# Norm transposes of a hybrid decoder layer: from TensorE and ScalarE to transposing DMA transfers

## The chip, the cores and the metric

The kernel runs on all 8 cores of one Trainium2 chip. Every core gets one of the 8 sequences of the batch and all weights, and the cores exchange nothing. The metric is the device time of the slowest core in microseconds.

## The reference, cut to what matters

One decoder layer for 4096 tokens of width 1024. Two RMS norms feed projections; a third ends the layer.

```python
u = rmsnorm(h, norm_mix_w[l])                     # norm k = 0
proj = u @ w_in[l]                                # 1024 x 2816
# ... two head groups: a chunked recurrence (HGRN2) and sliding-window attention
h = h + mix @ w_out[l]
v = rmsnorm(h, norm_ffn_w[l])                     # norm k = 1
gate = causal_depthwise_conv(v @ w_gate[l], conv_w[l], conv_b[l])
h = h + (jax.nn.silu(gate) * (v @ w_up[l])) @ w_down[l]
return rmsnorm(h, final_norm_w)
```

Tokens lie on partitions when a norm is computed. The projections contract over the 1024 features, so the normed tile has to be turned: features on partitions, tokens in the free dimension.

## The kernel before

The sequence goes through in 8 stages `st` of T = 512 tokens, each of 4 subtiles `s` of 128 tokens. `make_plan` writes one list of pieces, and each engine's program walks that list and issues the instructions that are its own, in list order; semaphores order the engines among each other. So an engine that waits in one piece holds back all its later pieces, and that holds for SP and POOL too, which issue the DMA transfers.

A stage has these parts, in this order:

- Input projection (`f`, `g`, `aq`, `q`, `hi`, `ak`, `av`): matmuls from `uT`, the turned norm k = 0.
- Mixer: both head groups, interleaved with the down projection (`down`) of the stage before. Then `final` of the stage before on its 4 subtiles: norm, write of `out` by SP (L984). After that SP's list has `x_load` of stage st + 1 (L972), 2 MB, for stages 1 to 6; it first waits (L971) until the 4 `out` transfers of the same buffer have landed.
- Output projection (`outproj`): for each subtile 16 matmuls (`out`, L632), two residual additions on DVE (L862), then norm k = 1.
- FFN (`ffn_gen`): 22 steps of 8 gate and 8 up matmuls (L642) from `vT`, the turned norm k = 1, with the convolution and the activation on ACT, POOL and DVE. Norm k = 0 of the next stage is interleaved here: piece `norm_a` of a subtile, two steps later its `norm_b`, one step later the `norm_a` of the next subtile. `delayed(..., 6)` starts it 6 steps in.

A norm has two pieces. In `norm_a`, ACT squares the subtile (L669, its elementwise output goes into `ubf` and is overwritten), POOL makes the factor (L939, L941), DVE writes the normed subtile in bf16 into `ubf[s % 2]` (L776). In `norm_b`, TensorE transposes the 8 blocks of 128 by 128 into a PSUM bank (L517), and ACT copies the bank into `uT` or `vT` (L674). There are two buffers `ubf`, so the Square of subtile s waits until the transposes of subtile s - 2 have read theirs (`ub_free`, L668). 64 `norm_b` pieces run in all: 32 of norm k = 0 and 32 of k = 1.

Weights come as tiles of up to 512 KB (in bf16) into a ring of NW = 6 slots. POOL issues the loads, up to 6 tiles ahead. On first use a tile is read as float32 and cast by the transfer (L896); SP then waits for it and writes the bf16 tile to a scratch tensor in HBM (L979, piece `w`), and all later uses load from there (L900). A slot whose tile is being written back is not loaded again before that write has landed. First uses fall in stage 0 and, for `w_down`, in the mixer of stage 1.

Of the kernel before, what the change touches and what calls it, by code (L numbers as in the profile page):

```python
# [9 lines left out]
AF = mybir.ActivationFunctionType  # L10
# [27 lines left out]
def _tiles(specs):  # L38
# [20 lines left out]

SIGNALS = {  # L60
    "norm_a": ("sqr", "var", "rstd", "ubf"),
    "norm_b": ("tr", "uT"),
    "f": ("proj", "fA", "fC", "cb", "fD", "zs", "kx", "kt", "eb"),
    "g": ("proj", "g1", "g2", "g3", "gsil"),
    "aq": ("proj", "aq"),
    "q": ("proj", "qt"),
# [28 lines left out]
}  # L95

FREES = {
    "norm_b": ("uT",), "f": ("zs",), "g": ("gsil",), "aq": ("aq",), "q": ("qt",), "hi": ("vt",), "ak": ("ak",),
    "av": ("av",), "hg3": ("st1",), "out": ("hadd",),
}  # L100

# [172 lines left out]
    return plan, wseq  # L274


def banks_of(piece, turn):

    kind = piece[0]
    if kind == "norm_b":  # L280
        return (turn % 2,)
    if kind in ("f", "g", "aq", "q"):
        return ((("f", "g", "aq", "q").index(kind) * 4 + piece[2]) % 8,)
    if kind == "hi":
        return (piece[2],)
    if kind == "ak":
        return (4,)
    if kind == "av":
        return (5,)
    if kind == "out":  # L290
        return (2 + (2 * piece[2] + piece[3]) % 4,)
    return ()


def build_nc():
# [30 lines left out]
    bank = {}  # L326
    bank_free = {}
    held = {}
    turn = 0
    for piece in plan:  # L330
        kind, key = piece[0], piece[1:]
        for b in banks_of(piece, turn):
            bank[piece] = b
            bank_free[piece] = held.get(b)
            k = key if kind == "norm_b" else key[:-1]
            held[b] = (FREES[kind][0],) + k
        if kind == "norm_b":
            turn += 1
        elif kind == "hg1":
            bank_free[piece] = (held.get(7), held.get(6))  # L340
            held[7], held[6] = ("ktok",) + key, ("stm",) + key
        elif kind == "hg3":
            bank_free[piece] = held.get(2)
            held[2] = ("st1",) + key
        elif kind == "hg5":
            held[7] = ("t1",) + key
        elif kind == "hg7":
            held[6] = ("lnr",) + key
        elif kind == "at1":
            bank_free[piece] = (held.get(4), held.get(5))  # L350
            if key[:2] != (0, 0):
                held[4] = ("ex0",) + key
            held[5] = ("ex1",) + key
        elif kind == "at3":
            bank_free[piece] = held.get(1)
            held[1] = ("oa",) + key
        elif kind == "at5":
            bank_free[piece] = held.get(1)
            held[1] = ("mixb",) + key
        elif kind == "down":  # L360
            b = (0, 3)[key[4]]
            bank[piece] = b
            if key[3] == 0:
                bank_free[piece] = held.get(b)
            held[b] = ("dadd",) + key[:3] + (key[4],)
        elif kind == "ffn_pe":
            bank[piece] = ((2, 3), (4, 5), (6, 7))[key[1] % 3]
            bank_free[piece] = tuple(held.get(b) for b in bank[piece])
            held[bank[piece][0]], held[bank[piece][1]] = ("gb",) + key[:2], ("act",) + key[:2]
# [39 lines left out]
    with ExitStack() as es:  # L409
# [66 lines left out]
        s_w = [es.enter_context(nc.semaphore(f"d_w{i}")) for i in range(NW)]  # L476
        s_wb = [es.enter_context(nc.semaphore(f"d_wb{i}")) for i in range(NW)]
        s_o = [[es.enter_context(nc.semaphore(f"d_o{i}{s}")) for s in range(NSUB)] for i in range(2)]
        block = es.enter_context(nc.Block())

        def ev(*key):
# [11 lines left out]
        def x_here(st):  # L493
            return s_x[st % 2], 16 * (st // 2 + 1)

        def blocks(st, s):
            return [(1, 1 + s)] if st == 0 and s == 0 else [(0, s), (1, 1 + s)]

        @block.tensor
        def tensor_program(eng):  # L500
# [6 lines left out]

            for piece in plan:
                kind, key = piece[0], piece[1:]
                if kind == "norm_b":  # L510
                    k, st, s = key
                    line.wait_ge(setup["pool"], 3)
                    line.wait_ge(*ev("ubf", *key))
                    bank_wait(bank_free[piece])
                    pv = psb(bank[piece]).rearrange("p (c t) -> p c t", t=P)
                    for c in range(KC):
                        ins = eng.transpose(out=pv[:, c, :], in_=ubf[s % 2][:, c * P:(c + 1) * P], identity=ident[:])  # L517
                    ins.then_inc(sems["tr"], 1)
                elif kind in ("f", "g", "aq", "q", "ak"):
                    st, h, w = key  # L520
                    m = h % 2
                    line.wait_ge(*ev("uT", 0, st, 3))
                    line.wait_ge(*w_here(w))
                    bank_wait(bank_free[piece])
                    for kc in range(KC):
# [17 lines left out]
                elif kind == "hg1":  # L543
                    st, s = key
                    cs = slice(s * P, (s + 1) * P)
                    line.wait_ge(*ev("kt", st, 3))
                    bank_wait(bank_free[piece][0])
                    pv = psb(7).rearrange("p (c t) -> p c t", t=P)
# [57 lines left out]
                elif kind == "at5":  # L606
                    line.wait_ge(*ev("oa", *key, 1))
                    pv1 = psb(1).rearrange("p (c t) -> p c t", t=P)
                    for c in range(4):
                        ins = eng.transpose(out=pv1[:, c, :], in_=oatt[:, c * P:(c + 1) * P], identity=ident[:])  # L610
                    ins.then_inc(sems["otr"], 1)
                elif kind == "down":
                    st, nh, pair, ti, si, w = key
                    s = pair * 2 + si
                    nfc, c0 = DOWN_TILES[ti]
                    line.wait_ge(*w_here(w))
                    line.wait_ge(*ev("act", st, c0 + nfc - 1))
                    if ti == 0:
                        bank_wait(bank_free[piece])
                    for fc in range(nfc):  # L620
                        c = c0 + fc
                        ins = mm(ps[bank[piece]][:, 0:512], lhsT=actT[:, c, s * P:(s + 1) * P], rhs=wtile(w)[:, fc, :], start=(c == 0), stop=(c == NFC - 1))  # L622
                    ins.then_inc(sems["dn"], 1)
                elif kind == "out":
                    st, s, nh, w = key
                    line.wait_ge(*ev("mixa", st, s))
                    line.wait_ge(*ev("mixb", st, s))
                    bank_wait(bank_free[piece])
                    for kc in range(KC):
                        wj = w + nh * 2 + kc // 4  # L630
                        line.wait_ge(*w_here(wj))
                        ins = mm(ps[bank[piece]][:, 0:512], lhsT=mixT[:, kc, s * P:(s + 1) * P], rhs=wtile(wj)[:, kc % 4, :], start=(kc == 0), stop=(kc == KC - 1))  # L632
                    ins.then_inc(sems["ho"], 1)
                elif kind == "ffn_pe":
                    st, c, w = key
                    m = c % 2
                    line.wait_ge(*ev("uT", 1, st, 3))
                    for half, sig in enumerate(("gt", "up")):
                        line.wait_ge(*w_here(w + half))
                        bank_wait(bank_free[piece][half])  # L640
                        for kc in range(KC):
                            ins = mm(ps[bank[piece][half]][:, 0:T], lhsT=wtile(w + half)[:, kc, m * P:(m + 1) * P], rhs=vT[:, kc, :], start=(kc == 0), stop=(kc == KC - 1))  # L642
                        ins.then_inc(sems[sig], 1)

        @block.scalar
        def scalar_program(eng):
# [8 lines left out]
            for piece in plan:  # L655
                kind, key = piece[0], piece[1:]
                if kind in ("norm_a", "final"):
# [6 lines left out]
                        line.wait_ge(*x_here(st))  # L664
                    else:
                        line.wait_ge(*ev("hadd", st, s, 1))
                    if ub_free[piece] is not None:
                        line.wait_ge(*ev(*ub_free[piece]))  # L668
                    act(out=ubf[s % 2][:], in_=xt[xb][:, s, :], func=AF.Square, accum_out=stat[:, 4 * i:4 * i + 1]).then_inc(sems["fsq" if kind == "final" else "sqr"], 1)  # L669
                elif kind == "norm_b":  # L670
                    k, st, s = key
                    line.wait_ge(*ev("tr", *key))
                    pv = psb(bank[piece]).rearrange("p (c t) -> p c t", t=P)
                    act(out=(vT if k else uT)[:, :, s * P:(s + 1) * P], in_=pv, func=AF.Copy).then_inc(sems["uT"], 1)  # L674
                elif kind == "f":
                    st, h, _ = key
                    b = bank[piece]
# [283 lines left out]
        def sync_program(eng):  # L961
# [3 lines left out]
            for piece in plan:  # L965
# [7 lines left out]
                elif kind == "w":  # L973
# [3 lines left out]
                    if first_of[wseq[j]] == j:  # L977
                        line.wait_ge(*w_here(j))
                        eng.dma_start(out=scr_d[:, scr_off[wseq[j]]:scr_off[wseq[j]] + a * b], in_=wsl[j % NW][:, 0:a * b]).then_inc(s_wb[j % NW], 16)  # L979
                elif kind == "final":  # L980
                    st, s = key
                    line.wait_ge(*ev("fin", *key))
# [71 lines left out]
```

## Time and profile before

| | |
|---|---|
| median of 3 runs | 1972.38 us (1971.56 to 1976.09) |
| profiled execution, device time | 1968.55 us |
| its span, slowest core | 1967.0 us (cores 1955.7 to 1967.0) |
| PE busy | 1605.3 us, 82% |
| DVE, ACT, POOL busy | 979.5, 782.8, 620.7 us |
| mean granted TensorE clock | 0.930 |
| transposes of the norms, L517 | 512 matmuls, 46.7 us busy |
| DMA moved | 309.69 MB; queue of POOL 43.5% of the engines' span, queue of SP 8.4% |

The busy times are sums over the span of one execution. The device time is 1.55 us more than the span. One stage takes about 232 us from FFN to FFN in the steady part. The rows further down are from views of this one execution, on the slowest core; "start us" counts from the start of the span.

### The profile page before, as it was taken

The numbers are of one execution on the slowest core, as the hardware profiler recorded it, in microseconds if no ns is written. First come the engines' busy times: TensorE is split into PE (matmuls) and PEld (weight loads), VectorE is DVE, ScalarE is ACT, GpSimd is POOL, SyncE is SP. The second block draws the span as 40 slices with busy tenths as digits, with TensorE's granted clock in tenths as the row PEclk, the third lists the DMA queues.
The fourth block names the chain that finished last, engine by engine and source line by source line (L and its number), as shares of the span: only waits on it lengthen the run. The fifth ranks groups of instructions, "written<-read, shape, count | busy, mean of one in ns | idle before, by whom it ended". The sixth has DMA issues, their size and how long they took to land.

```text
span 1967.0 us, 27752 instructions; the slowest of 8 cores (1955.7 to 1967.0 us)
## 1 busy us (share of the span) xinstructions
PE 1605.3 (82%) x8534; PEld 734.2 (37%) x8534; DVE 979.5 (50%) x1526; ACT 782.8 (40%) x1313; POOL 620.7 (32%) x1238
## 2 busy tenths in 40 slices
PE   0757787779978798878978799787998879887897
PEld 0333333334433343433434344333443434343343
DVE  1354444545545465454645556454654546445452
ACT  1443334334443344433453334433444434433330
POOL 2002531135411362123611255113631236112352
PEclk9968998989999899998999989898999989998999
DMA  9634995963435544464435544355443554355346
GB/s 231 155 76 83 217 235 116 235 227 129 152 113 157 189 139 130 140 199 154 147 111 166 188 150 150 101 167 193 145 145 118 181 172 146 112 160 173 129 145 220
DMA packets 84672, 309.69 MB, mean 157 GB/s; under 512 B 9264, under 2 KB 9392, under 8 KB 84400
## 3 DMA queue, kind: packets, MB, share of 16 engines
q0 software_dynamic: 68352, 247.50, 43.5%
q1 hardware_dynamic: 16176, 60.42, 8.4%
q8 instruction: 73, 1.20, 0.2%
q14 instruction: 71, 0.58, 0.1%
HBM read 291.10 MB, written 41.94 MB: 169 GB/s over the span
## 4 chain that ended last, share of the span: by engine, by line
PE 54%; DVE 16%; issue 10%; ACT 9%; DMA 7%; POOL 4%; DVEq 1%; POOLq 0%; ACTq 0%; SPq 0%
PE ps L642 26%; PE ps L622 12%; PE ps L526 4%; PE ps L632 4%; PE ps L534 3%; DMA wsl<-w_up 3%; DVE fD L784 2%; DVE stmp L821 2%; DMA wscr<-wsl 2%; POOL stat L941 2%; PE ps L517 2%; DMA xt<-x 1%; DVE PT L840 1%; DVE ubf L776 1%; DVE fC L781 1%
## 5 line engine op out<-in xcount | busy, mean ns | idle before, releaser
L642 PE MATMUL ps<-vT,wsl 128*128 128x512 bf16 x2816 | 640.6, 388 | 34.9 <-DMA wsl<-w_up 17.4
L900 POOL DMA_DIRECT2D wsl<-wscr x439 | 238.0, 542 | 700.0 <-PE ps L622 356.0
L642 PEld LDWEIGHTS ps<-vT,wsl 128*128 128x128 bf16 x2816 | 276.5, 100 | 384.5 <-issue 81.0
L622 PE MATMUL ps<-wsl,actT 128*128 128x512 bf16 x1408 | 344.7, 391 | 35.7 <-DVE xt L856 30.8
L526 PE MATMUL ps<-uT,wsl 128*128 128x512 bf16 x1088 | 273.5, 411 | 80.2 <-DVE fA L785 64.6
L867 DVE SCALAR_TENSOR_TENSOR cA<-Gb,csts,cA 128x512 f32<-128x512 f32 x176 | 132.0, 750 | 205.4 <-POOL cA L958 205.3
L743 ACT ACTIVATE Gb<-ps 128x512 f32<-128x512 f32 x176 | 105.1, 597 | 288.4 <-PE ps L642 288.3
L622 PEld LDWEIGHTS ps<-wsl,actT 128*128 128x128 bf16 x1408 | 129.7, 100 | 206.0 <-issue 83.7
L526 PEld LDWEIGHTS ps<-uT,wsl 128*128 128x128 bf16 x1088 | 109.1, 103 | 241.9 <-issue 139.0
L669 ACT ACTIVATE ubf<-xt 128x1024 bf16<-128x1024 f32 x96 | 100.8, 1050 | 207.1 <-DVE xt L862 132.2
L776 DVE SCALAR_TENSOR_TENSOR ubf<-xt,stat,nw3s 128x1024 bf16<-128x1024 f32 x64 | 82.2, 1284 | 196.8 <-POOL stat L941 196.8
L517 PE MATMUL ps<-ident,ubf 128*128 128x128 bf16 x512 | 46.7, 245 | 127.8 <-DVE ubf L776 127.8
L958 POOL TENSOR_SCALAR cA<-Gb,csts 128x512 f32<-128x512 f32 x176 | 150.7, 856 | 0.8 <-ACT t L749 0.8
L869 DVE SCALAR_TENSOR_TENSOR cA<-Gb,csts,cA 128x512 f32<-128x512 f32 x176 | 136.7, 777 | 18.7 <-DVE cA L867 0.5
L955 POOL COPY carry<-Gb 128x2 f32<-128x2 f32 x176 | 54.8, 312 | 257.6 <-ACT Gb L743 252.2
L632 PE MATMUL ps<-wsl,mixT 128*128 128x512 bf16 x512 | 128.6, 408 | 4.5 <-DMA wsl<-wscr 4.5
L718 ACT ACTIVATE Sbf<-Sst 128x512 bf16<-128x512 f32 x64 | 40.3, 629 | 183.9 <-DVE Sst L826 183.9
L517 PEld LDWEIGHTS ps<-ident,ubf 128*128 128x128 bf16 x512 | 38.0, 110 | 146.1 <-issue 138.3
L840 DVE TENSOR_TENSOR PT<-PT,amask 128x512 bf16<-128x512 bf16 x126 | 53.5, 425 | 57.6 <-ACT PT L731 54.2
L749 ACT ACTIVATE t<-cA 128x512 f32<-128x512 f32 x88 | 55.1, 626 | 65.5 <-DVE cA L869 65.5
L939 POOL TENSOR_SCALAR stat<-stat 128x1 f32<-128x1 f32 x96 | 18.4, 191 | 195.1 <-ACT ubf L669 192.4
L749 ACT ACTIVATE rs<-cA 128x512 f32<-128x512 f32 x88 | 55.1, 627 | 61.6 <-DVE cA L869 61.5
(107 smaller groups left out, 1719.8 us busy)
## 6 DMA issues: line engine op xcount, KB each, us to landing
wsl<-wscr POOLq DMA_DIRECT2D x409, 512.0 KB, 4.3
wscr<-wsl SPq DMA_DIRECT2D x47, 512.0 KB, 11.0
xt<-x SPq DMA_DIRECT2D x8, 2048.0 KB, 8.9
out<-xt SPq DMA_DIRECT2D x32, 512.0 KB, 3.5
wsl<-wscr POOLq DMA_DIRECT2D x30, 256.0 KB, 3.6
wsl<-w_in POOLq DMA_DIRECT2D x11, 512.0 KB, 13.1
wsl<-w_gate POOLq DMA_DIRECT2D x11, 512.0 KB, 15.3
wsl<-w_up POOLq DMA_DIRECT2D x11, 512.0 KB, 16.5
```

Of the source, the lines that this page charges most:

```text
L517: ins = eng.transpose(out=pv[:, c, :], in_=ubf[s % 2][:, c * P:(c + 1) * P], identity=ident[:])
L526: ins = mm(ps[bank[piece]][:, 0:T], lhsT=wtile(w)[:, kc, m * P:(m + 1) * P], rhs=uT[:, kc, :], start=(kc == 0), stop=(kc == KC - 1))
L622: ins = mm(ps[bank[piece]][:, 0:512], lhsT=actT[:, c, s * P:(s + 1) * P], rhs=wtile(w)[:, fc, :], start=(c == 0), stop=(c == NFC - 1))
L632: ins = mm(ps[bank[piece]][:, 0:512], lhsT=mixT[:, kc, s * P:(s + 1) * P], rhs=wtile(wj)[:, kc % 4, :], start=(kc == 0), stop=(kc == KC - 1))
L642: ins = mm(ps[bank[piece][half]][:, 0:T], lhsT=wtile(w + half)[:, kc, m * P:(m + 1) * P], rhs=vT[:, kc, :], start=(kc == 0), stop=(kc == K ...
L743: act(out=Gb[c % 2][:, 2:T + 2], in_=ps[((2, 3), (4, 5), (6, 7))[c % 3][0]][:], func=AF.Copy).then_inc(sems["gb"], 1)
L749: act(out=slb[c % 2][:], in_=cA[c % 2][:], func=AF.Silu).then_inc(sems["sl"], 1)
L776: stt(out=ubf[s % 2][:], in0=xt[st % 2][:, s, :], scalar=stat[:, 4 * i + 1:4 * i + 2], in1=nw3[:, k, :], op0=ALU.mult, op1=ALU.mult).then_ ...
L867: stt(out=ca[:], in0=G[:, 1:T + 1], scalar=convw[:, c, 1:2], in1=ca[:], op0=ALU.mult, op1=ALU.add).then_inc(sems["cv1"], 1)
L869: stt(out=ca[:], in0=G[:, 0:T], scalar=convw[:, c, 0:1], in1=ca[:], op0=ALU.mult, op1=ALU.add).then_inc(sems["cv2"], 1)
L900: eng.dma_start(out=dst, in_=scr_d[:, scr_off[wseq[j]]:scr_off[wseq[j]] + a * b]).then_inc(s_w[j % NW], 16)
L958: eng.tensor_scalar(out=ca[:], in0=G[:, 2:T + 2], scalar1=convw[:, c, 2:3], scalar2=convb[:, c:c + 1], op0=ALU.mult, op1=ALU.add).then_inc ...
```

## The change

`norm_b` leaves TensorE's and ACT's programs. In its place SP issues one transposing DMA transfer per subtile, from `ubf[s % 2]` straight into `uT` or `vT`, 128 x 1024 bf16 (256 KB). Each subtile position of each norm has a semaphore of its own (`turned`). Consumers wait on it: every piece of the input projection that reads `uT` and every FFN step waits for all four subtiles. The Square of subtile s waits until the transfer of subtile s - 2 has landed. The `norm_b` pieces stay at their places in the plan, now in SP's program between its `x_load`, `w` and `final` pieces. No PSUM bank is held for them any more.

```diff
+                elif kind == "norm_b":
+                    k, st, s = key
+                    line.wait_ge(*ev("ubf", *key))
+                    if k == 0 and st > 0:
+                        line.wait_ge(*ev("proj", "av", st - 1, 0))
+                    elif st > 0:
+                        line.wait_ge(*ev("up", st - 1, NFC - 1))
+                    eng.dma_start_transpose(out=(vT if k else uT)[:, :, s * P:(s + 1) * P], in_=ubf[s % 2][:]).then_inc(s_t[k][s], 16)
...
-                if kind == "norm_b":
-                    k, st, s = key
-                    line.wait_ge(setup["pool"], 3)
-                    line.wait_ge(*ev("ubf", *key))
-                    bank_wait(bank_free[piece])
-                    pv = psb(bank[piece]).rearrange("p (c t) -> p c t", t=P)
-                    for c in range(KC):
-                        ins = eng.transpose(out=pv[:, c, :], in_=ubf[s % 2][:, c * P:(c + 1) * P], identity=ident[:])
-                    ins.then_inc(sems["tr"], 1)
-                elif kind in ("f", "g", "aq", "q", "ak"):
+                if kind in ("f", "g", "aq", "q", "ak"):
                     st, h, w = key
                     m = h % 2
-                    line.wait_ge(*ev("uT", 0, st, 3))
+                    for s in range(NSUB):
+                        line.wait_ge(*turned(0, st, s))
...
-                    line.wait_ge(*ev("uT", 1, st, 3))
+                    for s in range(NSUB):
+                        line.wait_ge(*turned(1, st, s))
...
-                    if ub_free[piece] is not None:
+                    if ub_free[piece] is not None and ub_free[piece][0] == "tr":
+                        line.wait_ge(*turned(*ub_free[piece][1:]))
+                    elif ub_free[piece] is not None:
                         line.wait_ge(*ev(*ub_free[piece]))
...
-                elif kind == "norm_b":
-                    k, st, s = key
-                    line.wait_ge(*ev("tr", *key))
-                    pv = psb(bank[piece]).rearrange("p (c t) -> p c t", t=P)
-                    act(out=(vT if k else uT)[:, :, s * P:(s + 1) * P], in_=pv, func=AF.Copy).then_inc(sems["uT"], 1)
```

## Rows read from the trace of the kernel before

**Rows 1.** Stretches: us, busy and count of PE, PEld, DVE, ACT, POOL; clock, DMA share, GB/s.

```profile
182.00:283.00 101.00, 83.61 (x382) 36.66 (x383) 47.55 (x65) 33.91 (x55) 43.69 (x93) 0.95 1.02 218
439.00:521.00 82.00, 81.12 (x384) 36.64 (x385) 48.81 (x66) 34.37 (x56) 46.86 (x93) 0.96 0.42 143
```

**Rows 2.** Chain of waits from 200 to 300 us: start us, us, what.

```profile
220.50 16.15 DMA wsl<-w_up
236.71 12.20 DMA wscr<-wsl
```

**Rows 3.** Timeline, seam of stage 2: start us, us, instruction [idle before <-releaser].

```profile
653.75 1.01 PE L517 MATMUL ps<-ident,ubf 128*128 128x128 bf16 x8 [5.00 <-DVE ubf L776]
...
654.81 0.39 SPq L972 DMA_DIRECT2D xt<-x  x1
...
659.97 1.06 ACT L669 ACTIVATE ubf<-xt 128x1024 bf16<-128x1024 f32 x1 [2.96 <-DVE xt L862]
...
667.00 2.17 POOL L900 DMA_DIRECT2D wsl<-wscr  x4
667.15 1.28 DVE L776 SCALAR_TENSOR_TENSOR ubf<-xt,stat,nw3s 128x1024 bf16<-128x1024 f32 x1 [2.39 <-POOL stat L941]
...
671.17 4.42 PE L642 MATMUL ps<-vT,wsl 128*128 128x512 bf16 x10 [1.48 <-ACT vT L674]
```

**Rows 4.** Groups by line on PE, 671 to 753 us (FFN of stage 2).

```profile
L517 PE MATMUL ps<-ident,ubf 128*128 128x128 bf16 x32 | 2.4, 219 | 0.0
```

**Rows 5.** Timeline of PE in that FFN.

```profile
705.58 0.61 PE L517 MATMUL ps<-ident,ubf 128*128 128x128 bf16 x8
706.02 10.73 PE L642 MATMUL ps<-vT,wsl 128*128 128x512 bf16 x48
...
738.96 0.61 PE L517 MATMUL ps<-ident,ubf 128*128 128x128 bf16 x8
739.40 13.98 PE L642 MATMUL ps<-vT,wsl 128*128 128x512 bf16 x64
```

**Rows 6.** The DMA issues: out<-in, issuer, count, KB each, median us from issue to landing.

```profile
out<-xt SPq DMA_DIRECT2D x32, 512.0 KB, 3.5
wsl<-wscr POOLq DMA_DIRECT2D x30, 256.0 KB, 3.6
...
wscr<-wsl SPq DMA_DIRECT2D x47, 512.0 KB, 11.0
...
csts<-cst SPq DMA_DIRECT2D x1, 119.0 KB, 2.6
```

**Rows 7.** The x loads of L972, over the whole span.

```profile
DMA to landing us min/median/max: 7.8/8.9/27.7
```

**Rows 8.** Engine busy time by stretch around the landing of the x load.

```profile
659.00:662.00 3.00, 3.00 (x22) 1.59 (x21) 0.83 (x2) 2.03 (x3) 0.57 (x2) 1.00 0.91 374
662.00:664.00 2.00, 1.17 (x9) 0.47 (x8) 1.73 (x2) 0.03 (x1) 0.17 (x1) 1.00 0.03 8
```

**Rows 9.** Timeline of SP and ACT, output projection of stage 3.

```profile
886.57 0.39 SPq L972 DMA_DIRECT2D xt<-x  x1
...
893.86 1.06 ACT L669 ACTIVATE ubf<-xt 128x1024 bf16<-128x1024 f32 x1 [4.56 <-DVE xt L862]
```

**Rows 10.** Timeline of all engines at the start of the kernel.

```profile
14.71 24.69 SPq L979 DMA_DIRECT2D wscr<-wsl  x6
...
49.49 1.28 DVE L776 SCALAR_TENSOR_TENSOR ubf<-xt,stat,nw3s 128x1024 bf16<-128x1024 f32 x1 [4.57 <-POOL stat L941]
...
53.41 20.19 PE L526 MATMUL ps<-uT,wsl 128*128 128x512 bf16 x80 [1.37 <-ACT uT L674]
```

**Rows 11.** Timelines of ACT, SP and PE in the FFN of stage 0.

```profile
236.59 1.04 ACT L669 ACTIVATE ubf<-xt 128x1024 bf16<-128x1024 f32 x1
...
278.08 0.32 SPq L979 DMA_DIRECT2D wscr<-wsl  x1
...
...
283.44 15.70 PE L526 MATMUL ps<-uT,wsl 128*128 128x512 bf16 x72
```

More of the change, by code:

```diff
@@ L61 @@
     "norm_a": ("sqr", "var", "rstd", "ubf"),
-    "norm_b": ("tr", "uT"),
-    "f": ("proj", "fA", "fC", "cb", "fD", "zs", "kx", "kt", "eb"),
+        "f": ("proj", "fA", "fC", "cb", "fD", "zs", "kx", "kt", "eb"),
     "g": ("proj", "g1", "g2", "g3", "gsil"),
@@ L97 @@
 FREES = {
-    "norm_b": ("uT",), "f": ("zs",), "g": ("gsil",), "aq": ("aq",), "q": ("qt",), "hi": ("vt",), "ak": ("ak",),
+    "f": ("zs",), "g": ("gsil",), "aq": ("aq",), "q": ("qt",), "hi": ("vt",), "ak": ("ak",),
     "av": ("av",), "hg3": ("st1",), "out": ("hadd",),
@@ L274, in make_plan, with banks_of @@
     return plan, wseq
-def banks_of(piece, turn):
+def banks_of(piece):
     kind = piece[0]
-    if kind == "norm_b":
-        return (turn % 2,)
     if kind in ("f", "g", "aq", "q"):
@@ L328, in build_nc @@
     held = {}
-    turn = 0
     for piece in plan:
         kind, key = piece[0], piece[1:]
-        for b in banks_of(piece, turn):
+        for b in banks_of(piece):
             bank[piece] = b
             bank_free[piece] = held.get(b)
[L335 to L339, printed above, removed]
+            held[b] = (FREES[kind][0],) + key[:-1]
+        if kind == "hg1":
             bank_free[piece] = (held.get(7), held.get(6))
@@ L478, in build_nc @@
         s_o = [[es.enter_context(nc.semaphore(f"d_o{i}{s}")) for s in range(NSUB)] for i in range(2)]
+        s_t = [[es.enter_context(nc.semaphore(f"d_t{k}{s}")) for s in range(NSUB)] for k in range(2)]
         block = es.enter_context(nc.Block())
@@ L494, in x_here, with turned @@
             return s_x[st % 2], 16 * (st // 2 + 1)
+        def turned(k, st, s):
+            return s_t[k][s], 16 * (st + 1)
         def blocks(st, s):
@@ L509, in tensor_program @@
                 kind, key = piece[0], piece[1:]
-                if kind == "norm_b":
-                    k, st, s = key
-                    line.wait_ge(setup["pool"], 3)
-                    line.wait_ge(*ev("ubf", *key))
-                    bank_wait(bank_free[piece])
-                    pv = psb(bank[piece]).rearrange("p (c t) -> p c t", t=P)
-                    for c in range(KC):
-                        ins = eng.transpose(out=pv[:, c, :], in_=ubf[s % 2][:, c * P:(c + 1) * P], identity=ident[:])
-                    ins.then_inc(sems["tr"], 1)
-                elif kind in ("f", "g", "aq", "q", "ak"):
+                if kind in ("f", "g", "aq", "q", "ak"):
                     st, h, w = key
                     m = h % 2
-                    line.wait_ge(*ev("uT", 0, st, 3))
+                    for s in range(NSUB):
+                        line.wait_ge(*turned(0, st, s))
                     line.wait_ge(*w_here(w))
@@ L545, in tensor_program @@
                     cs = slice(s * P, (s + 1) * P)
+                    line.wait_ge(setup["pool"], 3)
                     line.wait_ge(*ev("kt", st, 3))
```

## The prediction, made before the changed kernel was run

> **What bounds the kernel now.** I read the busy times by stretch first. In the FFN of stage 1, 82.0 us long, PE is busy 81.12 us [rows 1]: from stage 1 on the FFN is PE's, and whatever else happens in it is hidden as long as PE doesn't stop. The FFN of stage 0 takes 101 us at a DMA share of 1.02 [rows 1], and its chain of waits alternates between landings of `w_up` and write-backs to scratch [rows 2]: there DMA is the bound. The third place is the seam from output projection to FFN, once per stage. It is neither PE's nor DMA's. In its timeline [rows 3] a chain runs over three engines for each subtile: residual addition on DVE, Square on ACT, factor on POOL, normed subtile on DVE; the last `ubf` ends at 667.15 + 1.28 = 668.43 us, and the first FFN matmul starts at 671.17. Everything on this chain is paid in full.
>
> **Norm k = 0, interleaved in the FFN.** Here the change removes PE work. The 32 transposes of one FFN show 2.4 us busy and no idle time before them [rows 4], so PE never waited for them. What one `norm_b` costs PE is the distance from its start to the next matmul: 706.02 - 705.58 = 0.44 us [rows 5]. Four per FFN in stages 1 to 6 make 24 x 0.44 = 10.6 us of gain. (In stage 0 DMA sets the pace, and stage 7 has no next norm.) ACT loses its copies too, which gains nothing where PE is the bound. The new transfers are hidden in these stages: the last subtile was turned from 738.96 on and the FFN's end is at 739.40 + 13.98 = 753.38 [rows 5], 14.4 us of cover. If a transfer took longer than that, the rest would be paid.
>
> **What a transposing transfer takes.** No transfer of this kind is in the trace. From below: the smallest plain one, 119 KB, lands after 2.6 us; of 256 KB loads the median is 3.6, of 512 KB writes of `out` 3.5. From above: SP's write-backs of 512 KB, made in the crowded stages, land after 11.0 [rows 6]. In a quiet moment I take 3.5 us, as these are the rows nearest in size. For the last subtile of a seam I take 5.5: it is issued 1.4 us after POOL begins to issue four loads of 512 KB [rows 3], together as much as one x load, which lands after 8.9 [rows 7], so it should come between 3.5 and 8.9, and nearer to its own time as it is the smaller.
>
> **The end of the seam.** After the last `ubf` there were 668.43 to 671.17 = 2.74 us (transposes, copy, waits). Now there are 5.5 us and some 0.2 for issue and wait: 3.0 us more, in stages 1 to 7, 20.7 us together (2.74 against 2.8 at the lower bound: nothing; against 11.2: 8.5 each, 59).
>
> **The Square behind the x load.** This is the largest term. Two buffers `ubf` exist, so the Square of subtile 2 now waits for the landing of subtile 0's transfer. SP's list has `x_load` just ahead of it. In stage 2 SP issues the x load at 654.81, and only then, at about 655.2, the first transfer; the Square of subtile 2 starts at 659.97 [rows 3]. The x load's 2 MB keep the DMA engines 0.91 busy from 659 to 662, and then the share drops to 0.03 [rows 8]. The x loads land 7.8 us after their issue at the least, 8.9 at the median [rows 7]. Behind it I put the transfer's landing at half of its quiet time more, so at 8.7 + 1.7 = 10.4 us after the x load's issue (8.7 lies between the two). The distance from the x load's issue to that Square is 5.2 us in stage 2 and 7.3 in stage 3 [rows 9], the ends of the six stages 1 to 6, whose mean is 6.1. So the Square starts 10.4 - 6.1 = 4.3 us later, and all of the chain behind it: 6 x 4.3 = 25.7 us. Behind the waiting Square on ACT stands only the next Square. Bounds: nothing, if the first transfer is not held by the x load (655.2 + 3.5 = 658.7, before the Square); 20 - 6.1 = 14 us per stage if it takes 11.0 after a landing at 9. Stage 7 has no x load, and stage 0 none in the seam. What PE gains in the seam by not stopping for the transposes (5.00 us idle before the first [rows 3]) is worth nothing, as DVE and ACT set the pace.
>
> **Stage 0 and the start.** At the start SP has the six write-backs of the first tiles ahead of its first transfer and is done with them at 14.71 + 24.69 = 39.40 us [rows 10]. With 5.5 us in that traffic the first lands at 45, the third `ubf` is ready 3.6 us later and the fourth at 50.3, its transfer lands at 54 to 56; before, the last `ubf` ended at 50.77 and the first matmul came at 53.41 [rows 10]. I take +2 us (-1 to +13). In the FFN of stage 0 SP's list has `w` pieces up to six tiles ahead, each waiting for a landing, in front of the transfers. The transfer of subtile 0 is behind the write-back issued at 236.71, which lands 12.20 later [rows 2], at 248.9; its Square of subtile 2 ran at 236.59 [rows 11]. Holding ACT until 249 holds the copies that POOL waits for before it issues the next load: I count 3 us, and 3 for subtile 3. The last write-back is issued at 278.08 and the input projection began at 283.44 [rows 11]; the last transfer is behind that write-back and lands near 290: 6 us. Together +12 (0 to 49, four waits at the full 12.20).
>
> **Sum.** -10.6 + 20.7 + 25.7 + 2 + 12 = +49.8 us. Made on the profiled execution, 1968.55 us (span 1967.0 plus 1.55), that is 2018; the median of the runs shown lies 3.8 higher, so I predict 2022 us.
>
> **Rivals.** First, the transfers are as cheap as plain ones and don't wait for the x load: then it gets faster. In the seam the Square waits nowhere, the end of the seam costs 0.1 to 1.0 us in 7 stages (2.6 to 3.5 us each), the FFN gives 10.6, and the Square of subtile 2 is early by up to 7.3 - 5.2 us where PE's matmuls had held it (mean 0.9 in 6 stages, 5.4). That is -9 to -16, near 1960 us. It decides if the first transfer lands within 5.2 us of the x load's issue and the last within 4.1 us (2.74 - 0.2 + 10.6 / 7). For it speaks that the share is 0.03 from 662 on [rows 8]; against it the 0.91 before. The Trainium skill, "Advanced Engine Details and Errata", X-Bar Transpose (TRN2), says that transposing transfers run as fast as ordinary ones; no run here has shown one.
>
> Second, the transfers are slow, near 11.0 us, the write-back's row [rows 6]. In stage 2 the first lands at 654.81 + 7.8 + 11 = 673.6, the third `ubf` is ready at 677.2, the fourth at 682.2, its transfer lands at 693.2: 22 us per stage if transfers overlap, 35 if they go one by one (673.6, 684.6, 695.6, 706.6). Six stages 132 to 214, stage 7 13 to 27, start 13, stage 0 25 to 49, less 10.6: +172 or more, 2145 us and up to 2260. The Trainium skill, "VectorE: DVE Perf Modes", The three transpose paths, gives 1309 ns for one 128 x 128 block through DMA against 390 through TensorE; eight in a row would be an estimated 10.5 us, and by it the sum would be this rival's.
>
> Third, SP's order in stage 0 costs its upper bound, 49 instead of 12, as each ACT wait delays the next float32 load and with it the chain of [rows 2]: +87, 2059 us. Against it: a pause of ACT lets the loads in flight catch up.
>
> **Chances.** Forecast 0.62 (its own range 1995 to 2050), first rival 0.14, second 0.13, third 0.11. The range is 1980 to 2160: it leaves out the first rival and the upper half of the second. This kernel can be told from no change beyond about 0.2%, 4 us. Of the first rival 0.10 is faster by more and 0.04 within; everything else is slower, 0.86.
>
> **What would show it.** In the changed trace: no PE idle in the FFN of stages 1 to 6 and 0.4 us less around each former `norm_b` (else the cover of 14.4 us failed); in the seams of stages 1 to 6 ACT idle before the third Square, released by a transfer, some 4 us, and none in stage 7; PE idle before the first FFN matmul, released by the last transfer, 5.7 us after the last `ubf`. Landings of the transfers near 3.5 alone and 5.5 beside loads; at 8 or more the second rival stands. Stage 0 shows in its FFN's length. The forecast is wrong if the third Square doesn't wait, or if FFN steps begin to wait for weights because the transfers hold up POOL's loads.

## The result, and the profile after

The changed kernel takes 2058.6 us at the median of 3 runs against 1972.38 before: ratio 1.0421, 95% interval 1.0380 to 1.0461, 86 us slower. The profiled execution took 2054.06 us on the device with a span of 2052.5, where the forecast made on that basis was 2018. The direction was right and the time lies in the range given, but the loss is 1.7 times the +49.8 that was worked out. Some runs, one of these three among them, fell into a slower state of the chip in which cores are granted a lower clock: medians count every run, ratios only the others.

The page of the changed kernel: engine busy times, the costliest group, and two of its DMA issues (KB where known, median us from issue to landing).

```profile
PE 1554.5 (76%) x7870; PEld 700.7 (34%) x8022; DVE 979.4 (48%) x1526; ACT 720.3 (35%) x1249; POOL 626.8 (31%) x1238
...
L634 PE MATMUL ps<-vT,wsl 128*128 128x512 bf16 x2760 | 631.1, 388 | 215.6 <-DMA vT<-ubf 187.4
...
uT<-ubf SPq DMA_TRANSPOSE x32, 5.4
vT<-ubf SPq DMA_TRANSPOSE x32, 6.3
```

PE's busy time is 51 us lower (46.7 of it the transposes; the trace also lacks some matmul records), ACT's 62, and the kernel is slower all the same. PE stands idle for 187.4 us before FFN matmuls, released by a transfer into `vT`. Before, its comparable wait was 127.8 us for `ubf`, ahead of the transposes. The busy times do not show the loss; the idle column does.

The timeline of the changed kernel in the seam of stage 2, which answers to [rows 3] (start us, us, instruction, idle before it and its releaser):

```profile
686.57 0.39 SPq L961 DMA_DIRECT2D xt<-x  x1
...
687.11 19.00 SPq L976 DMA_TRANSPOSE vT<-ubf  x4
...
695.80 1.06 ACT L663 ACTIVATE ubf<-xt 128x1024 bf16<-128x1024 f32 x1 [8.74 <-DMA vT<-ubf]
...
702.89 2.18 POOL L889 DMA_DIRECT2D wsl<-wscr  x4
703.04 1.28 DVE L765 SCALAR_TENSOR_TENSOR ubf<-xt,stat,nw3s 128x1024 bf16<-128x1024 f32 x1 [2.45 <-POOL stat L930]
...
712.91 1.44 PE L634 MATMUL ps<-vT,wsl 128*128 128x512 bf16 x3 [23.98 <-DMA vT<-ubf]
```

Both forecast waits are there. The third Square waits for the first transfer, 8.74 us idle; it starts 9.2 us after the x load's issue. And from the end of the last `ubf` (703.04 + 1.28 = 704.32) to the first FFN matmul there are 8.6 us where there were 2.74.

The same execution cut at its seams. Each column is a distance between first matmuls, so what one loses another does not repeat; us, before / after.

| stretch | before | after | difference |
|---|---|---|---|
| start to input projection 0 | 53.4 | 52.5 | -0.9 |
| stage 0: input to output projection | 101.6 | 102.7 | +1.1 |
| stage 0: output projection to FFN | 27.0 | 38.7 | +11.7 |
| stage 0: FFN to input projection 1 | 101.4 | 110.9 | +9.5 |
| stages 1 to 6: input to output projection | 720.3 | 728.3 | +8.1 |
| stages 1 to 6: output projection to FFN | 187.1 | 249.6 | +62.5 |
| stages 1 to 6: FFN to input projection | 491.2 | 480.0 | -11.2 |
| stage 7, up to the FFN | 151.6 | 157.0 | +5.4 |
| the rest | 133.5 | 132.8 | -0.7 |

The differences add up, but for rounding, to the 85.5 us by which the spans differ. Six seams carry 62.5 of them, 10.4 each. Where times of stretches are given below, they are of the slowest core of one execution, unless it says otherwise. For the FFN of stage 0 that matters: over the eight cores of one execution it takes 96.6 to 101.4 us before (mean 99.1) and 102.7 to 111.0 in the changed kernel (mean 107.2).

Stage 0 by its chain of waits in the changed kernel (start us, us, what), which answers to [rows 2]:

```profile
225.62 14.87 DMA wsl<-w_up
241.03 18.70 DMA uT<-ubf
...
275.87 11.19 DMA wsl<-w_up
287.54 17.09 DMA uT<-ubf
304.87 0.58 PE ps L516
```

Where loads and write-backs alternated, transfers now stand in the chain, and they take 17 to 19 us each. In the same stage one transfer occupies SP for 9.70 us of issue, against 1.23 in quiet stretches (timeline of SP):

```profile
241.03 9.70 SPq L976 DMA_TRANSPOSE uT<-ubf  x1
...
742.81 1.23 SPq L976 DMA_TRANSPOSE uT<-ubf  x1
```

### The profile page after: what moved, and what is told of

Its sections match the earlier page's. It is cut to its first block, busy times and chain, and to the rows that moved or that the text cites. A ratio compares the mean times of both kernels' runs of the same rounds, so it can differ in the third digit from the quotient of the medians.

```text
span 2052.5 us, 26606 instructions; the slowest of 8 cores (2040.0 to 2052.5 us)
## 1 busy us (share of the span) xinstructions
PE 1554.5 (76%) x7870; PEld 700.7 (34%) x8022; DVE 979.4 (48%) x1526; ACT 720.3 (35%) x1249; POOL 626.8 (31%) x1238
## 4 chain that ended last, share of the span: by engine, by line
PE 48%; DVE 14%; DMA 14%; issue 9%; ACT 9%; POOL 4%; DVEq 1%; POOLq 0%; ACTq 0%; another core or an unknown queue 0%; SPq 0%
PE ps L634 25%; PE ps L613 12%; DMA vT<-ubf 6%; PE ps L516 4%; PE ps L524 3%; DMA uT<-ubf 2%; DVE fD L773 2%; DMA out<-xt 2%; POOL stat L930 2%; DMA wsl<-w_in 2%; DVE stmp L810 2%; ACT ubf L663 1%; DMA wsl<-w_up 1%; DVE PT L829 1%; DVE fC L770 1%
## 5 line engine op out<-in xcount | busy, mean ns | idle before, releaser
L634 PE MATMUL ps<-vT,wsl 128*128 128x512 bf16 x2760 | 631.1, 388 | 215.6 <-DMA vT<-ubf 187.4
L516 PE MATMUL ps<-uT,wsl 128*128 128x512 bf16 x1066 | 280.3, 423 | 139.0 <-DVE fA L774 64.1
L858 DVE SCALAR_TENSOR_TENSOR cA<-Gb,csts,cA 128x512 f32<-128x512 f32 x176 | 136.8, 777 | 18.7 <-DVE cA L856 0.5
L623 PE MATMUL ps<-wsl,mixT 128*128 128x512 bf16 x504 | 116.3, 382 | 21.1 <-DVE xt L851 13.8
L623 PEld LDWEIGHTS ps<-wsl,mixT 128*128 128x128 bf16 x512 | 48.8, 98 | 87.0 <-issue 33.0
L930 POOL TENSOR_TENSOR stat<-stat,cns 128x1 f32<-128x1 f32 x96 | 73.9, 770 | 14.2
L770 DVE TENSOR_TENSOR fC<-fC,fB 128x512 f32<-128x512 f32 x32 | 22.2, 693 | 116.2 <-ACT fC L673 116.2
## 6 DMA issues: line engine op xcount, KB each, us to landing
wsl<-w_up POOLq DMA_DIRECT2D x11, 512.0 KB, 11.2
```

What stands on the lines that cost most here:

```text
L516: ins = mm(ps[bank[piece]][:, 0:T], lhsT=wtile(w)[:, kc, m * P:(m + 1) * P], rhs=uT[:, kc, :], start=(kc == 0), stop=(kc == KC - 1))
L858: stt(out=ca[:], in0=G[:, 0:T], scalar=convw[:, c, 0:1], in1=ca[:], op0=ALU.mult, op1=ALU.add).then_inc(sems["cv2"], 1)
L930: eng.tensor_tensor(out=rstd, in0=rstd, in1=nhalf, op=ALU.pow).then_inc(sems[c], 1)
```

## The experiments

All ratios are against the kernel before, run on the same chips beside them; its median there was 1974.9 to 1975.4 us. Gains against the changed kernel are differences between the spans of the profiled executions (2052.5 us for the changed kernel).

**1. The x load behind the transfers.**

```diff
-            if st + 1 < NST:
-                plan.append(("x_load", st + 1))
         outproj(st)
+        if 0 < st < NST - 1:
+            plan.append(("x_load", st + 1))
```

Expected: 

> The x load of stages 2 to 7 stands behind the four transfers of norm k = 1 in SP's list instead of ahead of them; nothing else differs from the changed kernel. Theory A (the x load holds the first transfer): the third Square starts on DVE's pace again, about 11.4 us after the first residual addition instead of 16.3, so 4.9 us less in each of six seams, about -29 us against the changed kernel, about 2029. Rival (the transfer alone is slow, 8.6 us wherever it stands): it is issued some 2.2 us earlier and still lands after the Square could start; the Square waits about 2 us and some 16 us are gained, 2042. The time from the last ubf to the first FFN matmul stays at 8.6 us under both, as the four weight loads still run beside the last transfer.

Measured: 2021.65 us, ratio 1.0245 (1.0222 to 1.0268); the span is 2018.6, 34 us less than the changed kernel's. The six seams are 36.9 us each instead of 41.6, 4.7 less, 28 together; the FFNs and mixers of these stages are 6 us shorter in sum. Nothing on ACT waits for `vT` any more. The four transfers of stage 2's norm k = 1 in this kernel, by the rows of their line:

```profile
L976 SPq DMA_TRANSPOSE vT<-ubf x4: 1217/1218/1678, 681.5 to 696.3; - x4
...
DMA to landing us min/median/max: 3.0/3.1/9.5
```

Alone, a transfer lands in 3.0 to 3.1 us. The one of 9.5 is the last, beside the four weight loads. So theory A holds, and the rival, a transfer that is slow by itself, falls.

**2. POOL's loads held until the last transfer has landed.**

```diff
             def load(j):
                 m, t = wseq[j]
+                if j in held_loads:      # the first tile asked for after a stage's last norm_b, k = 1
+                    line.wait_ge(*turned(1, held_loads[j], NSUB - 1))
```

Expected: 

> POOL issues the weight loads that follow the output projection only when the fourth transfer of norm k = 1 has landed; nothing else differs from the changed kernel. Theory B (the last transfer takes 8.2 us because four loads of 512 KB run beside it): it lands 3.0 to 3.6 us after its issue, about 4.7 us less in each of seams 1 to 7 and some 10 in stage 0, where casting loads run beside it: -33 to -43 us, about 2020. Rival (a transfer of this kind takes 8 us on its own, or is slow because the one before it is still under way): the seams stay as they are and the late loads make FFN's start wait for weights, 0 to +20 us.

Measured: 2017.53 us, ratio 1.0215 (1.0191 to 1.0240); the span is 2015.5, 37 us less than the changed kernel's. The six seams take 36.3 us instead of 41.6, 5.3 less, and stage 7's 31.3 instead of 36.6. In stage 2 (timeline):

```profile
700.16 1.28 DVE L774 SCALAR_TENSOR_TENSOR ubf<-xt,stat,nw3s 128x1024 bf16<-128x1024 f32 x1 [2.45 <-POOL stat L941]
704.91 1.44 PE L643 MATMUL ps<-vT,wsl 128*128 128x512 bf16 x3 [18.58 <-DMA vT<-ubf]
705.15 1.13 POOL L900 DMA_DIRECT2D wsl<-wscr  x2 [5.10 <-DMA vT<-ubf]
```

The gap after the last `ubf` is 3.5 us. Theory B holds for stages 1 to 7. In stage 0 it gains nothing on this core: the seam gets 10.7 us shorter and the FFN behind it 10.7 longer (121.6 from FFN to input projection against 110.9). Over the eight cores the two together lose 17 us on the mean against 22 in the changed kernel. DMA is the bound there, and most of what the held loads give to the seam is paid in the FFN.

**3. Both edits.**

Expected: 

> Both edits of the two kernels before. If the two causes are separate they add: -29 and -33 to -43, so about 1990, which is still over the 1972 of the kernel before by about what a quiet landing costs at the end of each seam (some 1 us) and stage 0's FFN with its write-backs (+9.5 us), less the 12 us that the FFNs gain. Rival (the transfers block each other in their queue): the sum falls short by 10 us or more.

Measured: 1992.76 us, ratio 1.0105 (1.0074 to 1.0136). The six seams are 31.4 us each against 31.2 before: the gains of 4.7 and 5.3 add to 10.2, and the two causes are separate. What is left of the loss is stage 0's FFN, 121.5 against 101.4 (111.2 to 121.5 over the cores). The 12 us that the expectation counted for the other FFNs are not there on this core: stages 1 to 6 take 491.0 us in sum against 491.2 before, four of them at a granted clock of 0.93 to 0.94. On the chain of waits of this kernel, in stage 0:

```profile
240.16 17.73 DMA uT<-ubf
...
284.12 20.64 DMA uT<-ubf
```

**4. Transfers for norm k = 0 of stages 2 to 7 only.**

```diff
+def by_dma(piece):
+    k, st = piece[1:3]
+    return k == 0 and st >= 2
...
-                elif kind == "norm_b":
+                elif kind == "norm_b" and not by_dma(piece):
```

Expected: 

> Only norm k = 0 of stages 2 to 7 goes through transposing transfers; norm k = 1 and the norms of stages 0 and 1 stay on TensorE and ScalarE as in the kernel before. Theory: in the FFN the transfer is hidden and PE loses 24 pieces of 0.44 to 0.5 us, so 10.6 to 12.6 us less than before, about 1961 (ratio 0.994). Rival (transfers disturb POOL's loads or ACT waits for a landing in the FFN): the FFNs of stages 1 to 6 stay at 82 us or longer and the kernel is not faster than 1972.

Measured: 1970.88 us, ratio 0.9986 (0.9968 to 1.0004): no difference that can be told. The FFNs did get shorter, 79.5 us against 81.8 (means of stages 2 to 6). But the part from input to output projection takes 120.3 us instead of 119.1, and the seam 32.3 instead of 31.3. One such stretch of stage 4, from 33 us after its input projection begins to its output projection (us, busy and count of each engine, granted clock, DMA share, GB/s), first of the kernel before:

```profile
1019.20:1104.20 85.00, 72.14 (x493) 35.01 (x494) 41.64 (x87) 37.22 (x68) 15.22 (x30) 1.00 0.49 153
```

and of this one:

```profile
1019.70:1107.10 87.40, 76.48 (x493) 36.41 (x494) 41.77 (x87) 37.31 (x67) 15.30 (x30) 0.94 0.50 151
```

The same 493 matmuls, 2.4 us more, at a granted clock of 0.94 instead of 1.00, and PE busy for 4.3 us more with them. Stages 4 and 6 differ most, by 2.4 us each. In the same stretch of stage 2 it is 0.9 us, before and in this kernel:

```profile
554.10:640.50 86.40, 75.37 (x492) 35.78 (x493) 41.60 (x87) 37.32 (x67) 14.92 (x30) 0.96 0.49 152
555.60:642.90 87.30, 76.14 (x492) 36.17 (x493) 41.69 (x87) 37.56 (x68) 15.28 (x30) 0.94 0.52 151
```

In 3 us pieces of stage 4 one sees where the clock falls to its lower level, 1.2 GHz (0.50 in these rows; 1.00 is 2.4 GHz). One place is late in the mixer, after a lull of PE. Two pieces of the kernel before, and the two that answer to them here:

```profile
1088.25:1091.25 3.00, 0.72 (x7) 0.14 (x3) 2.62 (x7) 0.63 (x1) 0.54 (x1) 1.00 0.74 218
1091.25:1094.25 3.00, 3.00 (x17) 1.22 (x16) 1.61 (x3) 0.05 (x1) 0.00 (x0) 1.00 0.13 49
...
1091.69:1094.69 3.00, 0.75 (x4) 0.32 (x4) 2.49 (x6) 0.63 (x1) 0.54 (x1) 1.00 0.75 221
1094.69:1097.69 3.00, 3.00 (x13) 1.08 (x12) 1.39 (x2) 0.57 (x2) 0.00 (x0) 0.64 0.10 40
```

PE did nearly the same before both, 0.72 and 0.75 us of work in 3, and only in one of the two did its clock fall.

**5. The same without any transfer**, to see whether their traffic does it.

```diff
-                elif kind == "norm_b" and by_dma(piece):
-                    ...
-                    eng.dma_start_transpose(out=(vT if k else uT)[:, :, s * P:(s + 1) * P], in_=ubf[s % 2][:]).then_inc(s_t[k][s], 16)
```

Expected: 

> As the kernel with transfers for norm k = 0 of stages 2 to 7 only, but those transfers are left out too, so uT keeps stage 1's values there: neither TensorE nor DMA turns anything in the FFN. Theory C (what the FFN gained is given back by a lower granted clock later in the stage, and that follows from the FFN's end and the seams, not from the transfers): FFN about 79.5 us as with the transfers, the part from input to output projection again 120.4 us against 119.1 before, time again about 1971. Rival (the transfers' traffic slows the mixer or the seam): these stretches go back to 119.1 and 31.5 us and the time falls to about 1961.

Measured: 1969.91 us, ratio 0.9992 (0.9969 to 1.0015). FFN 80.5 us, input to output projection 120.9, seam 30.7. The stretch of stage 4 here, which answers to that of 1019.70:

```profile
1017.40:1105.30 87.90, 75.48 (x492) 36.12 (x493) 41.73 (x87) 37.18 (x67) 15.32 (x30) 0.95 0.51 149
```

The lower clock is there with no transfer at all, so their traffic is not the cause. And leaving the work out altogether bought nothing: the gain that was to be had from norm k = 0 is not lost to DMA, it isn't there. It is no accident of one core either. From input projection 2 to input projection 7, five stages, the eight cores take 1159.7 to 1163.3 us before, 1155.8 to 1160.9 in number 4 and 1160.5 to 1161.0 here. The slowest cores of the three agree within 0.1 us (1160.8 to 1160.9).

**6. Both norms, but stage 0 as before.** As number 4 with `return st >= 2 or (st, k) == (1, 1)`, and the edits of 1 and 2.

Expected: 

> Transfers for both norms, with the x load behind them and POOL's loads held, but stage 0's norms and norm k = 0 of stage 1 stay on TensorE and ScalarE. Theory D (what is left of the loss with both edits, 18 us, is all stage 0's: its FFN took 121.5 us from start to input projection against 101.4): about 20 us less than with both edits everywhere, 1972, level with the kernel before. Rival (the loss is spread over the later seams): 1985 or more.

Measured: 1970.01 us, ratio 0.9981 (0.9963 to 0.9999); the span is 1967.0, 22 us less than number 3's. Theory D holds: stage 0's FFN is back at 102.5 us. This is the best version of the change that was tried, and it is level with the kernel before within 0.2%.

**7. An ordinary transfer of the same size, in pieces of 256 bytes.**

```diff
-                    eng.dma_start_transpose(out=(vT if k else uT)[:, :, s * P:(s + 1) * P], in_=ubf[s % 2][:]).then_inc(s_t[k][s], 16)
+                    eng.dma_start(out=(vT if k else uT)[:, :, s * P:(s + 1) * P], in_=ubf[s % 2][:].rearrange("p (c t) -> p c t", t=P)).then_inc(s_t[k][s], 16)
```

Expected: 

> The changed kernel with an ordinary transfer of the same 256 KB at each place, in pieces of 256 bytes, that copies the subtile without turning it; so uT and vT hold unturned data. Theory E (the slow landings beside other loads come from the transposing itself): alone it lands in about 3 us like the transposing one, beside four loads in 4 to 5 instead of 8.2, and beside stage 0's casting loads well below 14 to 19; about 2025. Rival (any 256 KB in small pieces in that company is as slow): landings and time as in the changed kernel, 2055.

Measured: 2048.59 us, ratio 1.0382 (1.0334 to 1.0429). The seams of stages 1 to 6 take 41.1 us, as with transposing (41.6). There theory E falls. In stage 0's FFN it does not: that takes 100.7 to 102.5 us on the eight cores (mean 101.7) against 102.7 to 111.0 with transposing (mean 107.2), so some 5 us of the loss there come with the turning. The landings are nearly as long, 10.0 to 17.0 us against 8.5 to 18.7; what does differ is how long SP is held by an issue (first of the changed kernel, then of this one, for the first transfer in that FFN, timelines of SP):

```profile
241.03 9.70 SPq L976 DMA_TRANSPOSE uT<-ubf  x1
...
247.27 0.61 SPq L976 DMA_DIRECT2D uT<-ubf  x1
```

Whether that is what costs the 5 us no run shows. In the timeline of this kernel's seam of stage 2, the Square waits and PE waits just as before:

```profile
681.22 0.39 SPq L961 DMA_DIRECT2D xt<-x  x1
...
681.76 18.12 SPq L976 DMA_DIRECT2D vT<-ubf  x4
...
690.71 1.06 ACT L663 ACTIVATE ubf<-xt 128x1024 bf16<-128x1024 f32 x1 [8.57 <-DMA vT<-ubf]
...
697.93 1.28 DVE L765 SCALAR_TENSOR_TENSOR ubf<-xt,stat,nw3s 128x1024 bf16<-128x1024 f32 x1 [2.45 <-POOL stat L930]
707.49 12.68 PE L634 MATMUL ps<-vT,wsl 128*128 128x512 bf16 x45 [23.49 <-DMA vT<-ubf]
```

**8. The transposing transfers issued by ACT**, at the same places of the plan, on a queue of their own.

```diff
-        # in SP's program
-                elif kind == "norm_b":
+        # the same lines in ACT's program
+                elif kind == "norm_b":
```

Expected: 

> All transposing transfers are issued by ACT, on its own queue, at the same places of the plan, instead of by SP behind the x load in SP's queue. Theory F (queue order holds the first transfer of a seam): it lands 3.1 to 5 us after its issue and the third Square starts on DVE's pace, 4.9 us less in six seams; against it ACT now spends the 1.2 us of each issue and waits for ubf itself. Rival (the 16 engines are shared and busy with the x load whoever issues): it lands when the x load is done, 8 us or more after its issue, and the seam is as long as in the changed kernel or longer.

Measured: 2072.58 us, ratio 1.0503 (1.0454 to 1.0553). The timeline of its seam of stage 2:

```profile
704.64 0.39 SPq L969 DMA_DIRECT2D xt<-x  x1
...
705.27 1.51 ACTq L671 DMA_TRANSPOSE vT<-ubf  x1
...
714.28 1.06 ACT L663 ACTIVATE ubf<-xt 128x1024 bf16<-128x1024 f32 x1 [8.01 <-DMA vT<-ubf]
```

The x load is in SP's queue and the transfer in ACT's, and it lands 8.9 us after its issue all the same. So queue order is not what holds it, and number 1 has shown that the x load is the cause. What is left is that both run on the same engines. The Trainium skill says so ("DMA: Bandwidth & Descriptors", Issuing engines are not separate DMA queues: transfers of all issuers run on the same 16 engines and interleave), and the trace agrees. What this kernel loses against the changed one, 16 us of span, is at the start, where ACT waits in its own list (input projection 0 begins at 69.1 us against 52.5; 53.4 before).

**9. The ordinary transfer in pieces of 2 KB.**

```diff
+                    eng.dma_start(out=(vT if k else uT)[:, 2 * s:2 * s + 2, :].rearrange("p c t -> p (c t)"), in_=ubf[s % 2][:]).then_inc(s_t[k][s], 16)
```

Expected: 

> The changed kernel with an ordinary transfer of the same 256 KB at each place, now in 128 pieces of 2 KB instead of 1024 of 256 bytes; again nothing is turned, and uT and vT hold unturned data. Theory G (pieces of 256 bytes lose against the large ones of the x load and of the weight loads when they share the engines): the first transfer of a seam lands 4 to 5 us after its issue, so the third Square hardly waits, the last one in 4 to 5, stage 0's in 5 to 8; some 6 to 8 us less per seam than the changed kernel, about 2000. Rival (what counts is the 2 MB ahead of or beside it, whatever the pieces): landings of 8 us and 2050 as before.

Measured: 2036.01 us, ratio 1.0307 (1.0288 to 1.0327). Alone it lands in 2.3 us. Beside the x load the Square of stage 2 still waits for it, and the six seams are 41.0 us on average. Of the 17 us of span to the changed kernel 8.4 lie ahead of input projection 1, where landings in stage 0's FFN took 9.3 to 14.7 us, and 3.4 in the six seams. Theory G falls for the seams: the company counts there and the size of the pieces hardly does.

```profile
679.30 0.39 SPq L961 DMA_DIRECT2D xt<-x  x1
...
679.84 17.74 SPq L976 DMA_DIRECT2D vT<-ubf  x4
...
688.53 1.06 ACT L663 ACTIVATE ubf<-xt 128x1024 bf16<-128x1024 f32 x1 [7.99 <-DMA vT<-ubf]
```

**10. More TensorE work in the FFN**, in the kernel before.

```diff
-                    for c in range(KC):
+                    for c in (list(range(KC)) if k == 0 and st >= 2 else []) + list(range(KC)):
                         ins = eng.transpose(out=pv[:, c, :], in_=ubf[s % 2][:, c * P:(c + 1) * P], identity=ident[:])
```

Expected: 

> The kernel before, with the eight TensorE transposes of each norm_b of norm k = 0 in stages 2 to 7 done twice. PE has 24 pieces of 0.44 us more in FFNs where it never idles. If PE time in the FFN is paid in full: +10.6 us, 1983 to 1986. If the clock takes and gives (theory C: what the FFN gains or loses is offset by the granted clock in the mixer and the seam): within 4 us of the kernel before.

Measured: 1997.93 us, ratio 1.0095 (1.0077 to 1.0114), which is 19 us and fits neither expectation. The FFNs take 83.4 us against 81.8, as 4 x 0.44 lets one expect; but input to output projection takes 120.9 here too, at a granted clock of 0.93:

```profile
1036.40:1124.30 87.90, 75.92 (x483) 36.70 (x493) 41.73 (x87) 37.33 (x68) 15.32 (x30) 0.93 0.50 149
```

So theory C is at best half right. The FFN's gain in numbers 4 and 5 is given back, in number 5 in the mixer, in number 4 half there and half in the seams, and this follows from no transfer. But it is no balance that takes where work is saved and gives where it is added: more work and less work both end at 120 to 121 us in this part. From input projection 2 to 7 the eight cores take 1177.4 to 1179.0 us here, so 8.8 us of added TensorE work (5 x 1.76) cost 14 us at the least, where as much left out gained some 1 us or less (numbers 4 and 5, means of the cores). In the kernel before, two of the six stages 2 to 7 take 117.9 us there (stages 4 and 6, with a stretch at a clock of 1.00) and four 119.4 to 120.4; number 3 has three such short ones too. What decides which of the two a stage gets is open. That the granted clock makes these stretches longer, and does not only follow them, is argued from PE's busy time for the same matmuls; no run changes the clock alone. The profiled span is 29.9 us over the one before, and 5 of these lie in stage 0's FFN, where nothing was edited: 106.4 us against 101.4. The cores of one execution differ by as much there, 99.0 to 106.4 here and 96.6 to 101.4 before, so these 5 are not to be read as an effect.

## Why the prediction was right, and where it was off

That the change loses, and at which two places of the seam, was foreseen with the mechanism. That the time falls into the range says less: 1980 to 2160 is wide, and the sum missed by 36 us. The seams of stages 1 to 7 cost 20 us more than the sum had, stage 0 10 more, norm k = 0 gave 8 less, and the start was 3 better.

- **Norm k = 0 in the FFN, -10.6 us.** The FFNs gained 11.2 us with no more idle time on PE than before, and the cover of 14.4 us was enough: the last transfer of stage 2's FFN landed in 6.2 us. The step that failed is what it is worth. The sum took a gain in the FFN as a gain of the kernel. Stages 1 to 6 pay 8.1 us back between input and output projection, and numbers 4 and 5 show the same without seams or DMA in play: 1971 and 1970 where 1961 was expected. The sum had no term for the mixer.
- **The Square behind the x load, +25.7 us (4.3 per seam).** Measured by taking it away: 4.7 per seam, 28. In stage 2's timeline the landing came 9.2 us after the x load's issue instead of 10.4, but the x load itself was issued 7.0 us after the first residual addition instead of 6.2, so less of it was covered: the Square came 16.3 us after that addition instead of 11.4. The mechanism was argued with SP's list and left open whether queue order or sharing does it; number 8 rules out the order in the queue, which leaves sharing. The transfer landed only 1 us after the x load (8.1 us), where the forecast had 1.7.
- **The end of the seam, +20.7 us (3.0 per seam).** This is the term that was mis-sized most in the seam. The last transfer took 8.2 us beside the four loads, not 5.5, and the gap became 8.6 us: 5.9 more instead of 3.0. The choice of "nearer to its own time as it is the smaller" was wrong. The small transfer landed about when 2 MB beside it would, as [rows 7] said of 2 MB with 8.9. Number 2 took 5.3 us per seam away.
- **Stage 0, +12 us, and the start, +2.** The start gained 0.9: transfers there landed in 3.0 to 5.6 us. Stage 0 lost 22.3. Its FFN's part, 9.5, is near the 12, but by luck: the forecast had ACT held until 249, when the write-back ahead of the transfer lands, and took the transfer behind it as free. In the changed kernel that transfer itself took 18.7 us and the Square of subtile 2 came at 259.82 instead of 236.59, and some 5 us of this FFN's loss go with the turning (number 7), which the forecast did not price. The other 11.7 is the seam of stage 0, for which the sum had nothing and gave no reason: the last transfer is issued at 179.70 beside four casting loads and takes 13.9 us. DMA's pace does not absorb it. When the loads wait (number 2) the seam is paid for in the FFN; as the change stands seam and FFN both pay, 21 us on the slowest core either way.
- **Stage 7, +3.0.** Its seam lost 4.4, by the same mis-sized term.
- **The rivals.** The first, transfers as cheap as plain ones, has its premise confirmed in the seams: alone a transfer lands in 3.0 to 3.1 us, the ordinary one of number 7 in 2.9, and it is no faster beside the x load (8.9 against 8.6). The Trainium skill ("Advanced Engine Details and Errata", X-Bar Transpose (TRN2)) says that they are as fast; these landings agree, while stage 0's FFN was some 5 us shorter with the ordinary ones. The rival's second condition, no waiting beside the x load, failed. The second rival, 11 us each, holds in stage 0 only, where landings took 8.5 to 18.7 us from its last seam transfer on. The 1309 ns per block of the Trainium skill ("VectorE: DVE Perf Modes", The three transpose paths) times eight made an estimate of 10.5 us; alone the eight blocks of one transfer take 3.1, so in this kernel the blocks of one transfer don't add up. The third rival, stage 0 at its upper bound, was nearest in time (2059) and is not what happened: stage 0 took 22 us, not 49, and the seams the rest.

## What to carry to other kernels

Price a small DMA on a critical path by the transfers that are under way when it is issued, not by its own size: 256 KB took 3.1 us alone, 8 to 9.5 in most seams beside 2 MB, and among casting loads 8.5 to 20.6 from SP's queue, turned or not, and up to 36.2 from ACT's. Before moving work from TensorE to DMA, look for the place where the result is waited for at once; here 2.74 us of transposes and copy were replaced by a landing, and putting large loads behind it (numbers 1 and 2) gave back 10 us per seam. And a saving inside a PE-bound stretch has to be read over the whole stage: here the mixer and the seams took it back, at a lower granted clock, and only the time of the whole kernel showed it.

## What the runs showed of the hardware

- Issuing one transposing transfer of 128 x 1024 keeps SP busy for 1.23 us in quiet and up to 9.70 us in stage 0; the ordinary one in 256-byte pieces takes 0.59 at the median and 2.77 at the most, in 2 KB pieces 0.47 and 0.70. On ACT (number 8) one transposing issue took 18.8 us.
- A transfer's landing beside the x load of stage 2 is the same, 8.6 to 8.9 us, for transposing, 256-byte and 2 KB pieces, and from SP's and ACT's queue.
- The stretch of stage 4 with the same 493 matmuls (some records are missing) takes 85.0 us at a granted clock of 1.00 and 87.4 to 87.9 at 0.93 to 0.95. Numbers 4, 5 and 10, with shorter or longer FFNs, sat at the lower one in this stage. Why is open.
- Numbers 4, 5 and 6 give TensorE less to do, and their slowest cores take the same 1160.8 to 1160.9 us for five stages as the kernel before. What sets this time is open.
